# Neighbourhood attention: the value products with the queries on the partitions, the division after them, and two transposes a pair

### Which function is being tuned?

```python
s = jnp.einsum('brchd,brjkhd->bhrcjk', qg, k_blk).astype(jnp.float32) * scale + bias[None]
s = jnp.where(in_win[:, None, :], s, -jnp.inf)
p = jax.nn.softmax(s.reshape(B, H, rows, GRID_W, kh * GRID_W), axis=-1)
o = jnp.einsum('bhrcjk,brjkhd->brchd', p, v_blk)
return jnp.concatenate([na_out, ssd_out], axis=-1) @ w_out
```

### Which lines change?

The exponentials are turned undivided. The value products swap their operands: the turned weights are stationary (128x128), v moves (64 columns), so the queries are on the partitions of the result; eight products a pair in place of four. VectorE's new `weighted(i)` divides the result out of bank 5 (128x256) by the sums into the first quarter of the pair's score buffer; TensorE's new `o_turn(i)` transposes it back (two transposes) into the upper half of bank 5; ScalarE's and VectorE's `values(i)` read it there. `divide(i)` shrinks to one reciprocal of four sums. In ScalarE's order `values(0)` and `values(1)` move behind the split of p0+23 and `scores(3)`; in VectorE's order the split of p0+23 comes between `weighted(0)` and `values(0)`.

```diff
+        def hood_o(i):
+            return ev.xc[:, (8, 12, 4)[i % 3], :]
...
                 def turn(i, kk):
-                    on.wait_ge(made, "hood", i)
+                    on.wait_ge(exped, "hood", i, 1)
...
                     clear(5)
                     for kk in range(2):
                         on.wait_ge(copied, "hood", i, kk)
+                    for t in range(2):
                         for hh in range(2):
-                            h = 2 * i + hh
-                            m = mm(bank(5)[64 * hh:64 * hh + 64, 0:256], ev.vn[:, kk, 64 * h:64 * h + 64], hood_PT(i)[:, kk, hh, :], kk == 0, kk == 1)
+                            n, h = 128 * t + 64 * hh, 2 * i + hh
+                            for kk in range(2):
+                                m = mm(bank(5)[:, n:n + 64], hood_PT(i)[:, kk, hh, 128 * t:128 * t + 128], ev.vn[:, kk, 64 * h:64 * h + 64], kk == 0, kk == 1)
                     m.then_inc(*valued("hood", i))
+
+                def o_turn(i):
+                    on.wait_ge(made, "ohood", i)
+                    for t in range(2):
+                        m = pe.transpose(bank(5)[:, 256 + 128 * t:384 + 128 * t], hood_o(i)[:, 128 * t:128 * t + 128], ident[:, :])
+                    m.then_inc(*flipped("ohood", i))
                     emptied[5] = [(act_lo, "ohood", i)]
...
                 values(0)
                 turn(1, 1)
                 out_ssd(0, 1)
+                o_turn(0)
                 scores(3)
                 turn(2, 0)
                 values(1)
                 turn(2, 1)
-                out_ssd(1, 1)
+                out_ssd(1, 1, lambda: o_turn(1))
+                values(2)
                 out_hood(0, 0)
-                values(2)
+                o_turn(2)
                 turn(3, 0)
                 turn(3, 1)
-                out_ssd(2, 1)
-                values(3)
-                out_ssd(3, 1)
+                out_ssd(2, 1, lambda: values(3))
+                out_ssd(3, 1, lambda: o_turn(3))
                 out_hood(1, 0)
...
                 def values(i):
-                    on.wait_ge(valued, "hood", i)
+                    on.wait_ge(flipped, "ohood", i)
                     on.wait_ge(squared, "ssd", 1)
-                    act.activation(ev.oTh[:, i, :, :], bank(5)[:, 0:256].rearrange("p (t n) -> p t n", t=2), ACT.Copy).then_inc(*act_hi("ohood", i))
+                    act.activation(ev.oTh[:, i, :, :], bank(5)[:, 256:512].rearrange("p (t n) -> p t n", t=2), ACT.Copy).then_inc(*act_hi("ohood", i))
...
                 turn(1, 0)
-                values(0)
                 turn(1, 1)
                 ring.fill(1, p0 + 19)
+                values(0)
                 turn(2, 0)
-                values(1)
                 turn(2, 1)
                 scores(3)
+                values(1)
...
                     if i == 3:
                         on.wait_ge(turned, "hood", 0, 1)
+                        on.wait_ge(flipped, "ohood", 0)
...
                 def divide(i):
-                    P, a = hood_P(i), 12 * (i % 3)
-                    for t in range(2):
-                        n = a + 6 * t
-                        on.wait_ge(exped, "hood", i, t)
-                        dve.reciprocal(ev.sm[:, n + 4:n + 6], ev.sm[:, n + 2:n + 4]).then_inc(*made("rc", i, t))
-                        on.wait_ge(made, "rc", i, t)
-                        for hh in range(2):
-                            v = TS(P[:, t, hh, :], P[:, t, hh, :], ev.sm[:, n + 4 + hh:n + 5 + hh], None, ALU.mult)
-                    v.then_inc(*made("hood", i))
+                    s = hood_sums(i)
+                    on.wait_ge(exped, "hood", i, 1)
+                    if i == 3:
+                        on.wait_ge(made, "ohood", 0)
+                    dve.reciprocal(s[:, :, 4:6], s[:, :, 2:4]).then_inc(*made("rc", i))
+
+                def weighted(i):
+                    on.wait_ge(valued, "hood", i)
+                    on.wait_ge(turned, "hood", i, 1)
+                    on.wait_ge(made, "rc", i)
+                    TT(hood_o(i).rearrange("p (t h d) -> p t h d", t=2, h=2), bank(5)[:, 0:256].rearrange("p (t h d) -> p t h d", t=2, h=2),
+                       spread(hood_sums(i)[:, :, 4:6], 3, 64), ALU.mult).then_inc(*made("ohood", i))
...
                 divide(2)
+                weighted(0)
+                ring.fill(1, p0 + 19)
                 values(0)
-                ring.fill(1, p0 + 19)
                 scores(3)
+                weighted(1)
                 values(1)
                 divide(3)
+                weighted(2)
+                values(2)
                 ring.fill(1, p0 + 20)
                 ring.need(p0 + 24)
-                values(2)
+                weighted(3)
                 values(3)
                 ring.fill(1, p0 + 21)
```

More of the change, by code:

```diff
@@ L2535, in scores, with hood_sums @@
                         dve.tensor_reduce(ev.sm[:, a + 6 * t:a + 6 * t + 2], P[:, t, :, :], AX.X, ALU.max, negate=True).then_inc(*peaked("hood", i, t))
+                def hood_sums(i):
+                    return ev.sm[:, 12 * (i % 3):12 * (i % 3) + 12].rearrange("p (t n) -> p t n", t=2)
                 def divide(i):
-                    P, a = hood_P(i), 12 * (i % 3)
-                    for t in range(2):
-                        n = a + 6 * t
-                        on.wait_ge(exped, "hood", i, t)
-                        dve.reciprocal(ev.sm[:, n + 4:n + 6], ev.sm[:, n + 2:n + 4]).then_inc(*made("rc", i, t))
-                        on.wait_ge(made, "rc", i, t)
-                        for hh in range(2):
-                            v = TS(P[:, t, hh, :], P[:, t, hh, :], ev.sm[:, n + 4 + hh:n + 5 + hh], None, ALU.mult)
-                    v.then_inc(*made("hood", i))
+                    s = hood_sums(i)
[9 more added lines that the diff above has]
+                       spread(hood_sums(i)[:, :, 4:6], 3, 64), ALU.mult).then_inc(*made("ohood", i))
                 def values(i):
                     on.wait_ge(act_hi, "ohood", i)
-                    TT(ev.oTl[:, i, :, :], bank(5)[:, 0:256].rearrange("p (t n) -> p t n", t=2), ev.oTh[:, i, :, :].bitcast(F32), ALU.subtract).then_inc(*act_lo("ohood", i))
+                    TT(ev.oTl[:, i, :, :], bank(5)[:, 256:512].rearrange("p (t n) -> p t n", t=2), ev.oTh[:, i, :, :].bitcast(F32), ALU.subtract).then_inc(*act_lo("ohood", i))
                 ring.need(p0 + 4)
```

### Where does the old version spend its time?

How to read it: one execution, slowest core, us unless ns; L and a number is a source line. 1 busy time by engine, 2 the same in 40 slices (tenths; PEclk the granted TensorE clock), 3 DMA queues, 4 the chain that set the end, 5 groups by cost and what they waited for, 6 DMA issues and landing times.

```text
span 1606.2 us, 19343 instructions
## 1 busy us (share of the span) xinstructions
PE 1586.4 (99%) x7770; PEld 1313.7 (82%) x7770; DVE 1016.7 (63%) x1106; ACT 789.5 (49%) x961; POOL 74.0 (5%) x102
## 2 busy tenths in 40 slices
PE   9999999999999999999999999999999999999999
PEld 7888887888888888898888889977788887678887
DVE  6756677755566555746655476878656457956463
ACT  5545456534354343545543455745444345844342
POOL 1000000100000000100100010010000002000000
PEclk9999999999999999999999999999999999999999
DMA  9555542656565565642565555433455554245551
GB/s 372 180 210 213 190 168 106 239 177 241 181 223 206 194 231 194 219 189 108 193 232 194 214 197 193 163 113 91 154 224 216 204 185 186 88 154 196 200 226 56
DMA packets 88837, 301.99 MB, mean 188 GB/s; under 512 B 26503, under 2 KB 51719, under 8 KB 55978
## 3 DMA queue, kind: packets, MB, share of 16 engines
q1 hardware_dynamic: 88460, 300.17, 51.5%
q10 hardware_dynamic: 288, 0.59, 0.1%
HBM read 287.06 MB, written 1.05 MB: 179 GB/s over the span
## 4 chain that ended last, share of the span: by engine, by line
PE 86%; DVE 8%; ACT 2%; issue 1%; POOL 1%; DMA 1%; SPq 1%; DVEq 0%; ACTq 0%
PE ps L565 83%; DVE wl L2026 2%; PE ps L574 1%; ACT wh L1327 1%; SPq L2883 1%; PE ps L673 1%; DMA raw<-in_w 0%; DVE tmp L2057 0%; POOL st L2795 0%; DVE x L2059 0%; DVE wl L2011 0%; DVE smg L2707 0%; POOL st L2792 0%; DVE xc L2532 0%; DVE scg L2720 0%
## 5 line engine op out<-in xcount | busy, mean ns | idle before, releaser
L2026 DVE TENSOR_TENSOR wl<-raw,wh 128x2048 fp32r<-128x2048 f32 x254 | 571.9, 2288 | 118.5 <-ACT wh L1327 118.4
L565 PE MATMUL ps<-wh,xTh 128*128 128x512 f32 x1408 | 554.2, 394 | 3.7 <-DVE wl L2026 1.1
L565 PE MATMUL ps<-wh,xTl 128*128 128x512 f32 x1408 | 548.7, 390 | 0.0
L565 PE MATMUL ps<-wl,xTh 128*128 128x512 f32 x1408 | 548.2, 389 | 0.0
L1327 ACT ACTIVATE wh<-raw 128x2048 fp32r<-128x2048 f32 x256 | 476.8, 1909 | 7.9 <-PE ps L565 4.8
L565 PEld LDWEIGHTS ps<-wh,xTh 128*128 128x128 f32 x1408 | 264.4, 188 | 62.6 <-issue 2.4
L565 PEld LDWEIGHTS ps<-wh,xTl 128*128 128x128 f32 x1408 | 264.2, 188 | 55.8
L565 PEld LDWEIGHTS ps<-wl,xTh 128*128 128x128 f32 x1408 | 264.5, 188 | 53.1
L2792 POOL TENSOR_SCALAR st<-st 128x1 f32<-128x1 f32 (+2 forms) x46 | 28.6, 622 | 1350.8 <-ACT tmp L1346 791.7
L565 PE MATMUL ps<-xTh,wh 128*128 128x256 f32 x192 | 54.6, 284 | 0.0
L565 PE MATMUL ps<-xTl,wh 128*128 128x256 f32 x192 | 54.3, 283 | 0.0
(11 more groups left out here) (361 smaller groups left out, 2027.3 us busy)
## 6 DMA issues: line engine op xcount, KB each, us to landing
raw<-in_w SPq DMA_DIRECT2D x256, 1024.0 KB, 5.2
gains<-in_rows SPq DMA_DIRECT2D x18, 512.0 KB, 4.1
raw<-in_w SPq DMA_DIRECT2D x8, 512.0 KB, 9.6
hxa<-hsa SPq DMA_DIRECT2D x128, 16.0 KB, 2.3
hxb<-hsb SPq DMA_DIRECT2D x128, 16.0 KB, 2.3
hxc<-hsc SPq DMA_DIRECT2D x128, 16.0 KB, 2.2
hxd<-hsd SPq DMA_DIRECT2D x128, 16.0 KB, 2.1
hxe<-hse SPq DMA_DIRECT2D x128, 16.0 KB, 1.9
```

Of the source, the lines that this page charges most:

```text
L565: return pe.matmul(o, lhs, rhs, start=start, stop=stop, skip_group_check=False)
L2026: TT(wl[:, p % RAW, :], raw[:, p % RAW, :], wh[:, p % RING, :].bitcast(F32), ALU.subtract).then_inc(*lo(p))
```

### What were the times without the change?

| | us |
|---|---|
| median of 3 runs | 1607.78 (1607.54 to 1607.84) |
| the profiled execution's own time | 1607.56 |
| its span, first to last instruction | 1606.2 |
| TensorE busy | 1586.4 (99%) |
| VectorE busy | 1016.7 (63%) |
| ScalarE busy | 789.5 (49%) |

### What was predicted before the run?

The prediction took TensorE to bound the kernel: 3.8 us of added work, less 2.2 of waits removed, plus 3.2 of new waits, made 4.8 us more, 1612.6 us. The stated range was 1610.0 to 1615.2.

### Faster or slower?

Run time stayed within half a per cent, up by 0.39%.

The changed kernel takes 1614.82 us (median of 5 runs, 1612.15 to 1615.90) against 1607.78 (5 runs, 1607.54 to 1608.33): a ratio of 1.0039, 95% interval 1.0026 to 1.0053. It is slower by 7.0 us where 4.8 was forecast, and the time lies inside the stated range (1610.0 to 1615.2), near its top. The profiled execution took 1612.93.

What follows compares the result with a forecast made beforehand.

Steps and rivals of the forecast that it cites:

- The bound: Whole span: TensorE is busy 99% and carries 86% of the chain, so work added to it is paid in full.
- VectorE's relief: Dividing a pair takes 1.45 us; one reciprocal of 0.16 stays, so `scores(1)` runs 1.3 earlier.
- The products: Value products on TensorE: 1.81 us a pair against 1.13 before, adding 4 x (1.81 - 1.13) = 2.7 us.
- priced by the columns that move: Rival for each pair's eight products: moving columns set the price, 0.56 us a pair, total 1607.6; chance 0.05.
- The transposes: `o_turn` on TensorE, two transposes a pair at 0.27 us, adding 4 x 0.27 = 1.1 us.
- The waits that go: TensorE's waits before `scores(2)`, `turn(1, 1)` and `out_hood(0, 0)` vanish: 0.85 + 0.44 + 0.89 = 2.2 us removed.
- The new wait: TensorE idles 2.6 us before `values(1)`, until VectorE's low part of pair 0, queued behind the split of p0+23.
- The two small waits: TensorE waits 0.3 us at `values(2)` and 0.3 us at the stage's end.
- The sum: Whole kernel: 3.8 - 2.2 + 3.2 = 4.8 us more, giving 1612.6 us.
- the forecast's own range: Whole kernel: 1611.7 to 1614.6 us, from unknown prices of transposes, products and the two small waits.
- The clock: Rival: after the new idle time TensorE returns at 1.2 GHz for as long as it idled, 2.6 us more; chance 0.06.

Runs made afterwards that it cites:

- the kernel that was kept busy: The changed kernel with seven more matmuls of 512 columns into bank 4 ahead of the wait of `values(1)`: 1612.38 us, ratio 1.0029.
- the kernel with the old products: The changed kernel with the four half-width value products of before in place of the eight, all else kept: 1610.65 us, ratio 1.0017.
- the kernel before with the wait: The kernel before with pair 0's values behind the split of p0+23 in the orders of ScalarE and VectorE: 1610.91 us, ratio 1.0016.

### Why was the prediction right?

**The bound.** TensorE bounds the kernel, and what the change puts on it was paid in full. Nothing of it was hidden by VectorE's relief beyond the three waits that were named, and nothing behind the stage gave it back: 5.05 us at the last output products, 5.4 in the whole span (1611.6 against 1606.2).

**The products: right, 0.3 too dear.** Taken at 1.81 a pair; they take 1.73, 1.83 (behind the wait), 1.70 and 1.70, a mean of 1.74, and 4 x (1.74 - 1.13) = 2.4 in place of 2.7. The two experiments that take the products away measure 2.4 to 2.6 and 2.3. The rival "priced by the columns that move" is excluded: half the columns, and half as long again. The Trainium skill, page "TensorEngine Tiling (Array Packing)", section "Performance Considerations", whose rule speaks for the old form when one side has 64 columns, agrees here, with 1.02 us for the tiled form against 1.74.

**The transposes: 0.3 too dear as well.** Taken at 0.27 a pair. To the start of the next group `o_turn` takes 0.14 in pair 0 (1118.21 to 1118.35), 0.14 in pair 1 at full clock (1125.88 to 1126.02, the kernel that was kept busy), 0.21 in pair 2 and 0.13 in pair 3. But what stands behind pays too: the next matmul starts 0.31 later where 0.23 is usual (1126.02 to 1126.33), and the mask rows of `scores(3)` take 0.65 (1118.35 to 1119.00) where they took 0.55 before (1118.92 to 1119.47). Counted with that, the term is about 0.8 in place of 1.1, which is 0.21 a pair, the share of eight transposes in 0.85 that was named as the low value.

**The waits that go: right.** All three are gone; the transposes of the gated norm came 0.80 earlier (1109.17 against 1109.97; 0.85 forecast), and VectorE waited for GpSimd's power in front of the norm, as said. But that these waits went is worth little by itself: with old products and the split later, the change is even with the kernel before.

**The new wait: right, to the tenth.** T, the start of what follows `out_ssd(0, 1)`, is 1118.21, and the products of pair 1 start at 1123.10 = T + 4.89 (T + 4.88 forecast). The idle time marked is 2.38 and, with the pipeline's drain, the 2.6 forecast (1123.10 less the start of the transposes, 1120.06, less their 0.41). Moving the split takes it away, and making the same order in the kernel before brings it there: shown both ways. The two small waits were right too: 0.37 in front of `values(2)` where the clock is full (0.3 forecast; its T + 7.15 should be 4.88 + 1.81 + 0.41 = 7.10, which makes it 0.4), and 0.2 at the end of the stage (0.3).

**The sum.** By these measured terms 2.4 + 0.8 - 2.1 + 2.6 + 0.4 + 0.2 = 4.3; the one run at full clock shows 1612.15 - 1607.78 = 4.4, and 4.8 was forecast. The ends of the forecast's own range don't follow from its terms as named: these add up to 1611.8 and 1615.2, where 1611.7 and 1614.6 are given.

**The clock: a rival that came true beside the forecast, and the step that failed.** The forecast's own line had a full clock, and gave its fall a chance of 0.06 and a price of 2.6 us. By the mean clock (0.998 and 0.997) it fell in four of five runs, the profile of one of them shows it, and the median run is 2.7 us over the run at full clock. The step that failed is the judgement that the clock would stay up since it had stayed up at 0.89. The length of the idle time alone did not decide: in the same profile of the kernel before, TensorE waits 1.2 us at another place, with a full clock behind it (TensorE's waits, the last number is the longest):

```profile
PE ps L1184 <- ACT PTg L1926: 1.4, 2, 1.2
```

while in two other profiles the clock fell behind 0.7 us (last section). That the price of 2.6 meets the median's 2.7 is luck: the rival had TensorE come back at the lower level for as long as it had idled; in the profile it came back at the upper one, fell 2 us later, and cost 0.9 us by the last output products. Without the clock the forecast would have been 0.4 too slow; with it, it is 2.2 too fast. And the median of 1614.82 lies above the 1614.6 that the forecast's own range ended at; it is inside the stated range because that was stretched to the clock's rival.

### What carries over to other kernels?

On an engine that bounds the kernel, price a product by the nearest row of the same form, stationary and moving sizes both; here halving the moved columns while giving up two tiles side by side cost 0.6 us a pair. When a step's release moves behind another instruction in a hand-written order, follow the bank or buffer that it releases to the next user: one split in the wrong place was worth 5 us of the 7. And count an idle time of TensorE with what can come behind it, a stretch at half clock: 2.4 us brought it in most runs here, 0.7 us in some. Work put into such a gap, or moved there, can make the kernel faster.

### What did the runs show of the hardware that was not expected?

The clock fell to its lower level not only behind the 2.4 us wait but, in some runs, behind about 0.7 us of idle time that follows 64-column products, and three matmuls in that gap kept it up in the profile and took the spread away. The changed products have no part in it: the kernel before with the split later, whose program up to there is that of the kernel before, shows it in its profile (busy time and granted clock by stretch, columns as above):

```profile
1092.00:1096.00 4.00, 3.28 (x9) 2.51 (x9) 3.97 (x8) 1.19 (x1) 0.00 (x0) 0.62 0.25 52
```

The first `out_ssd` took 4.45 us there (1092.92 to 1097.37) against 2.86 in the profile of before, but the execution was only 0.6 us over its kernel's median, since the wait of 0.64 in front of `scores(2)` was gone. The kernel before may pay as much in some of its own runs: of the 29, the six from 1608.18 to 1608.48 all have a mean clock of 0.998 or 0.999, and the nineteen at 1.000 end at 1607.93. No trace of such a run was kept, so this is not shown.

How soon the clock fell behind the long wait differed: about 2 us after TensorE was back at work in the profile of the changed kernel (1123.10 to 1125.2), 0.5 to 0.7 us after in those of the kernel with the old products (1122.68 to 1123.3) and of the kernel before with the wait (1124.05 to 1124.5).

The runs of one kernel differ by up to 3.8 us (the changed kernel) and 2.5 us (the kernel before with the wait). In the profiled execution of the changed kernel six matmuls and a pair of transposes took 1128.36 - 1125.38 = 2.98 us, where the kernel that was kept busy took 1126.02 - 1124.41 = 1.61: 1.4 us in that stretch, of which 0.9 was left at the end of the attention, since the small wait in front of `values(2)` was gone behind the fall. One such fall doesn't explain 3.8 us. A second one in the same run, behind the 0.7 us gap, would add to it; no trace shows both, and a kernel with both gaps filled was not run, so this is open.

The version that beats both kernels, as far as 11 runs tell, is the kernel before with the split later, 1606.82 us, though its interval still takes in no change.
